# First norm of a decoder trunk: sum of squares on VectorE, first product tile stored unnormalised, norm worked out under the third tile

**Trace summary.** One profiled execution on the slowest core, in us unless ns is written; L12 is line 12 of the kernel. 1 busy time (PEld: TensorE's weight loads), 2 busy tenths in 40 slices (PEclk: granted clock), 3 DMA queues, 4 the chain that ended last, 5 costly groups with the idle time before them and its releaser, 6 DMA issues.

```text
span 2946.6 us, 42460 instructions
## 1 busy us (share of the span) xinstructions
PE 2881.2 (98%) x17576; PEld 2719.4 (92%) x17576; DVE 1201.1 (41%) x1460; ACT 695.5 (24%) x1206; POOL 168.7 (6%) x122
## 2 busy tenths in 40 slices
PE   7999999999999999999999999998999999999999
PEld 7879959978996999999999999975899999999999
DVE  6443444444344543333333345456543323333233
ACT  3231132123113322111221132135322211122111
POOL 3000000000000200000000012124220000000000
PEclk9999999999999999999999999999999999999999
DMA  3222141122113111111111112230011111111112
GB/s 130 72 101 63 33 143 61 47 97 76 61 55 120 40 51 43 47 43 46 46 43 46 46 43 77 68 89 15 22 43 47 43 47 43 47 46 46 43 46 77
DMA packets 91091, 173.20 MB, mean 59 GB/s; under 512 B 9792, under 2 KB 15168, under 8 KB 90304
## 3 DMA queue, kind: packets, MB, share of 16 engines
q1 hardware_dynamic: 89056, 166.10, 17.7%
q10 hardware_dynamic: 1920, 5.41, 0.8%
HBM read 142.54 MB, written 25.56 MB: 57 GB/s over the span
## 4 chain that ended last, share of the span: by engine, by line
PE 92%; DVE 4%; ACT 2%; issue 1%; DMA 0%; POOL 0%; ACTq 0%; SPq 0%; DVEq 0%
PE ps L1257 81%; PE ps L1399 2%; DVE wlo L831 1%; PE ps L1655 1%; PE ps L1405 1%; PE ps L1297 1%; PE ps L1394 1%; PE ps L1628 1%; PE ps L1639 1%; DVE s L935 1%; DVE hlo L839 1%; PE ps L1382 1%; ACT e_a L749 1%; PE ps L1367 1%; ACT o_tok L619 0%
## 5 line engine op out<-in xcount | busy, mean ns | idle before, releaser
L1257 PE MATMUL ps<-hhi,whi 128*128 128x352 f32 x3168 | 690.5, 326 | 20.7 <-DVE hlo L839 15.8
L1257 PE MATMUL ps<-hlo,whi 128*128 128x352 f32 x3168 | 687.0, 325 | 0.0
L1257 PE MATMUL ps<-hhi,wlo 128*128 128x352 f32 x3168 | 682.0, 324 | 0.0
L1257 PEld LDWEIGHTS ps<-hhi,whi 128*128 128x128 f32 x3168 | 538.3, 189 | 24.1 <-DVE hlo L839 17.0
L1257 PEld LDWEIGHTS ps<-hhi,wlo 128*128 128x128 f32 x3168 | 543.0, 189 | 0.0
L1257 PEld LDWEIGHTS ps<-hlo,whi 128*128 128x128 f32 x3168 | 540.9, 188 | 0.0
L831 DVE TENSOR_TENSOR wlo<-wraw,whi 128x512 fp32r<-128x512 f32 x424 | 337.6, 803 | 477.2 <-ACT whi L569 477.1
L569 ACT CAST whi<-wraw 128x512 fp32r<-128x512 f32 x424 | 261.0, 618 | 1103.6 <-PE ps L1257 1099.0
L869 DVE TENSOR_TENSOR x<-ps,x 128x1056 f32<-128x1056 f32 x168 | 210.9, 1256 | 541.6 <-PE ps L1257 541.5
L1257 PE MATMUL ps<-ahi,whi 128*128 128x352 f32 x1920 | 416.5, 325 | 2.1 <-DVE x L869 2.1
L1257 PE MATMUL ps<-alo,whi 128*128 128x352 f32 x1920 | 415.0, 324 | 0.0
(11 more groups left out here) (157 smaller groups left out, 1677.2 us busy)
## 6 DMA issues: line engine op xcount, KB each, us to landing
wraw<-in_weights SPq DMA_DIRECT2D x424, 256.0 KB, 2.6
s<-in_state_in SPq DMA_DIRECT2D x32, 512.0 KB, 3.7
out_state_s<-s SPq DMA_DIRECT2D x32, 512.0 KB, 2.8
zr<-z_a ACTq DMA_DIRECT2D x40, 132.0 KB, 2.4
x<-in_xT SPq DMA_DIRECT2D x8, 528.0 KB, 8.6
rope_tab<-in_tables SPq DMA_DIRECT2D x4, 1056.0 KB, 4.9
out_yT<-x SPq DMA_DIRECT2D x8, 528.0 KB, 2.7
out_state_p<-s_ret SPq DMA_DIRECT2D x4, 512.0 KB, 2.8
```

The lines of the kernel that those rows point to most:

```text
L1257: mm = pe.matmul(ps[:, 3 * (m % 2) + t, 0:TB], a[:, slot, w], b[:, s * KG + k, t * TB:(t + 1) * TB], start=(first and j == 0), stop=(last ...
```

**Old kernel.**

| what | before |
|---|---|
| device time, median of 3 runs | 2945.62 us (2945.57 to 2949.5) |
| profiled execution: its own time | 2948.39 us |
| profiled execution: span | 2946.6 us |
| busy PE / DVE / ACT / POOL | 2881.2 / 1201.1 / 695.5 / 168.7 us |
| chain that ended last | PE 92%, DVE 4%, ACT 2% |
| first 50 us, high part of a k tile on ACT (L575) | 1.17 us, the last one starts at 24.8 |
| first 50 us, square of a k tile on ACT (L579) | 1.07 us |
| DMA of a k tile of x | issued 0.75 to 7.7, landing 4.0 to 10.8 us after its issue |
| TensorE idle before k tiles 3, 4, 6 and 7 of the first products | 1.17, 3.11, 0.85, 1.67 us |

**Reference program.**

```python
def rms_norm(x, g):
    xf = x.astype(jnp.float32)
    y = xf * lax.rsqrt(jnp.mean(xf * xf, axis=-1, keepdims=True) + EPS)
    return (y * g.astype(jnp.float32)).astype(x.dtype)

def retention(h, s0, pos, w_in, w_out):        # h = rms_norm(x, norm_mix[0])
    proj = (h @ w_in).astype(jnp.float32)
    q = proj[..., :H * dk].reshape(B, T, H, dk)
    k = proj[..., H * dk:2 * H * dk].reshape(B, T, H, dk)
    ...
    q = rope(q, pos)
    k = rope(k, pos) * (dk ** -0.5)
    ...
```

**Change tried.**

- DVE adds up the squares of the first norm, after its eight low parts; POOL keeps the norms after that one. ACT first makes all eight high parts and then the eight squares.
- DVE copies tile 0 from PSUM to SBUF without the factor, and multiplies it by the factor in SBUF once that is there.
- TensorE makes the transposes that spread the factor between the two slabs of tile 2, where they stood ahead of tile 2.
- Slabs 4, 5 and 6 are split by ACT before the root, and by DVE before the norm; before, slab 4 was, and 5 and 6 came after.

```diff
@@ gpsimd
             pool.memset(q_sel[:, :], 0.0).then_inc(qsel_zero, 1)
-            sum_squares(0)
             sum_squares(1)
             sum_squares(2)
@@ scalar
             for k in range(DT):
                 act.wait_ge(x_in[k], 16)
-                gain_x(k, 0)
+                act.mul(hhi[:, k, :], x[:, k, :], cst[:, C_GAIN + k:C_GAIN + k + 1]).then_inc(h_hi, 1)
                 if k < 3:
                     split(0, -LEAD + 1 + k, -LEAD + 2 + k)
+            for k in range(DT):
+                if k >= 2:
+                    act.wait_ge(sum_done, k - 1)
+                act.activation(sq[:, k % 2, :], x[:, k, :], ACT.Square).then_inc(sq_done, 1)
@@ scalar, ret_head
-                split(quad, 1 if first else 0, 2)
+                split(quad, 1 if first else 0, 4)
                 if first:
                     roots(norm_use(0), D)
-                split(quad, 2, 8)
+                split(quad, 4, 8)
@@ vector
                 gain_x(k, 0)
                 if k < 3:
                     split(0, -LEAD + 1 + k, -LEAD + 2 + k)
+            dve.wait_ge(sq_done, 2)
+            dve.tensor_tensor(ssum[:, :], sq[:, 0, :], sq[:, 1, :], ALU.add).then_inc(sum_done, 2)
+            for k in range(2, DT):
+                dve.wait_ge(sq_done, k + 1)
+                dve.wait_ge(sum_done, k)
+                dve.tensor_tensor(ssum[:, :], ssum[:, :], sq[:, k % 2, :], ALU.add).then_inc(sum_done, 1)
@@ vector, ret_head
                 for m in range(4):
-                    split(quad, 1 if first and m == 0 else 2 * m, 2 * m + 2)
                     if first and m == 0:
+                        dve.wait_ge(slab_used, 3)
+                        dve.tensor_copy(blocks(tmp[:, 0, :]), bank_set(0)).then_inc(mt_free, 1)
+                        split(quad, 1, 4)
                         norm(0)
-
-                    read_normed(m, n + (3 if first and m == 0 else 2 * m + 2), tmp[:, m % 2, :])
+                        dve.wait_ge(mt_free, 1)
+                        dve.tensor_tensor(tmp[:, 0, :], tmp[:, 0, :], rst[:, :], ALU.mult).then_inc(first_normed, 1)
+                        dve.wait_ge(first_normed, 1)
+                    else:
+                        if not (first and m == 1):
+                            split(quad, 2 * m, 2 * m + 2)
+                        read_normed(m, n + 2 * m + 2, tmp[:, m % 2, :])
                     if m % 2:
                         rope(h, m // 2, mt)
@@ tensor, first_products
                     if k == KG + 1:
                         norm(0, -1)
                 mm.then_inc(slab_used, 1)
-                norm(0, 0)
@@ tensor, ret_head
                 for m in range(2 if first else 0, 8):
-                    product(m, mt + m, quad, 2 * m, 2, hhi, hlo)
+                    product(m, mt + m, quad, 2 * m, 2, hhi, hlo, None,
+                            (lambda s: s or norm(0, 0)) if first and m == 2 else None)
```

More of the change, by code:

```diff
@@ L231, in trunk @@
         rst_done = sem("rst_done")
+        first_normed = sem("first_normed")
         zq_done = sem("zq_done")
```

**Effect.** New time over old: 0.9963, so close to no change.

The changed kernel takes 2936.28 us, median of 7 runs (2930.75 to 2939.98), against 2948.19 us for the kernel before beside it (7 runs, 2945.57 to 2949.89). The ratio is 0.9963, with a 95% interval of 0.9953 to 0.9972: faster by 0.37%. The profiled execution took 2937.58 us, its span is 2935.8 us.

A forecast was written before the change was run, and what follows sets the result against it. TensorE was taken to be held up in the first 50 us by slow low parts and the norm ahead of tile 2. Tile 2 12.3 us earlier, 2.1 given back, net 10.1 off 2945.6: 2935.5 us, range 2932.5 to 2940.0.

The forecast's parts named there:

- main mechanism: First 50 us: without GpSimd's adds, VectorE's low parts cost 1.32 us, not 3.4, and stay ahead of TensorE (6.8 us idle).
- The sum of squares: Before tile 2: squares after all high parts, from about 19.7; seven VectorE adds of 1.3 us end near 32.2.
- The wait at the column sums: Before tile 2: TensorE wants the sum at 31.8 us, so 0.4 us of wait; tile 2 starts near 37.2.
- The price of the norm under the third tile: Between tile 2's slabs: the transposes and a short wait give back 2.1 us of the 12.3 us gained.
- VectorE's backlog: Norm, multiply, tile 1 and rotation run late on VectorE; next split ends near 56.3, tile 3's second slab wants it at 56.9.
- The fear that VectorE would be late slab after slab: Tiles 2 to 4: late slabs make TensorE wait repeatedly at low clock, ending at 2949 us; chance of slower 0.02.

**Why the prediction held, and where it was off.**

The prediction gave 2935.5 us (2932.5 to 2940.0) and faster with a chance of 0.88; measured were 2936.28 us, faster by 0.37%. Its main mechanism was right; two of its terms were mis-sized, and part of the close agreement is luck.

**The main cause, as predicted.** VectorE's low parts (the low halves of the split activations, one for each k tile) were slow because GpSimd added squares at the same time. In the kernel before, the low part of a k tile took 1.3 us without such an add and 3.5 us under one, and five of them took 15.00 us; with the adds gone they took 6.24. TensorE needs each of them for its next k tile, and its 6.8 us of waits between k tiles, with the stretch of low clock behind the longest, went away. With this part of the change alone the kernel took 2937.64 us against 2947.67 before, and the first 100 us were shorter by 7.6 of the 9.0 us that the whole change takes out of them. Four adds on GpSimd that nothing needed, put into the changed kernel, made a low part beside them 3.5 us again and made the first 100 us 9.2 us longer, 3.46 us of it in a wait for the sum of squares, whose adds on VectorE now came later. The Trainium skill, page "SBUF — State Buffer", section "SBUF: two separate sides", says that VectorE and GpSimd hold a shared pair of ports as an exclusive lock for a whole instruction, and that a VectorE operation with two SBUF inputs takes part in this against a GpSimd one that reads SBUF. The traces agree on both sides: a low part, with two inputs in SBUF, took 3.52 us in place of 1.3, which is 2.2 us more, as if it first stood out most of an add (2.47 us where GpSimd adds undisturbed); and a copy of the same size from PSUM, made while GpSimd was adding, took its usual 1.26 us.

**The sum of squares, nearly when predicted.** The squares behind all high parts and seven adds of 1.3 us were to end at 32.2 us; they ended at 32.02. This rests on the engine: with the same order but the adds on GpSimd they ended at 40.4, TensorE stood idle for 8.44 us, and the kernel took 2947.09 us against 2947.67, no gain. Whether the adds on VectorE would do as well with the old order, the squares between the high parts, was not tried.

**The wait at the column sums, mis-sized.** The column sums are 18 thin matmuls that add the squares up over the partitions. The step said 0.4 us of wait ahead of them and nothing behind it, and the third tile 28.2 us after the first matmul (37.2 less 9.00). It started after 30.1 us (38.62 less 8.54). The sum was ready within 0.2 us of its forecast, but TensorE had started 0.46 us earlier, and the column sums came 0.8 us later than the matmuls ahead of them allowed (0.63 us of this is idle time in the profile). Then, behind the wait and the thin column sums, its granted clock fell: four groups of three matmuls at the low pace, 0.88 us a group in place of 0.48, which cost about 1.5 us (the granted clock of 34.0 to 37.5 us reads 0.54, near the lower level of 1.2 GHz, after 1.00 from 14.4 to 34.0). With the column sums one k tile later TensorE didn't wait, the clock stayed at 1.00, and the first 100 us were 2.6 us shorter. That is the step that missed: the price of a short wait was taken as its length. That the wait brought the clock down is likely but not isolated, because moving the column sums changed their place too.

**The price of the norm under the third tile, set too high.** The prediction took off 2.1 us for the transposes that spread the norm, and a wait, between the third tile's two slabs; they took 1.56 (from 44.56 to 46.12). The move alone, with the adds left on GpSimd, gained 2.1 us in the first 100 us, and the kernel took 2943.34 us against 2947.67.

**VectorE's backlog, thin margin as predicted.** The next weight split was to end near 56.3 us, 0.6 us before the fourth tile's second slab wanted it at 56.9. It started at 56.27 and ended near 56.9, and TensorE came to that slab at 57.5: both were some 0.6 us later than forecast, and the margin held. The fear that VectorE would be late slab after slab didn't come true: from the third tile to the first transposes of v TensorE waits only for the spreading of the norm.

**The terms added up.** Forecast were 10.1 us; from the first matmul to the first transposes of v the kernel is 8.96 us shorter. The difference is the lost clock and the longer wait (1.9 us at the start of the third tile), less the cheaper spreading (about 0.5 us) and small differences. The medians differ by 11.9 us, more than either. So the close agreement of 2935.5 and 2936.28 us is in part luck: the forecast counted down from 2945.6 us, the median of three runs, while the kernel before took 2948.19 us beside the changed one; these 2.6 us, and the 1.1 us by which the first 100 us gained less than forecast, were made good by 2.9 us from outside that stretch. What is shown are the 9 us. In the profiled executions 0.46 us more is an earlier landing of the first weights. What follows the first 97 us took between 2845.3 and 2849.9 us in seven profiled executions of six variants and the kernel before, in no order that follows the changes. This scatter goes with the clock that TensorE was granted in a stretch of attention late in the kernel, which the change doesn't touch; the remaining 2.5 us or so between the medians are of its size, and aren't shown to be the change's.

**What to carry to other kernels.**

Look at the duration of one VectorE line in different stretches. Where an operation takes two or three times as long beside GpSimd work on SBUF, GpSimd isn't free help, and the time it takes from VectorE may stand on TensorE's path. Moving work to the engine that already feeds TensorE can still win. Here the moved work stood behind what TensorE needed next, and the sum still came within 1 us of TensorE's need. An operation that may have to wait is best put where its input is surely there: here the column sums, 1.46 us of matmuls later, made the first 100 us 2.6 us shorter. A gain of some us in a kernel of 2.9 ms is best measured between two landmarks close to the change.

**What the runs showed that was not expected.**

- A wait of 0.63 us in front of the thin column sums was followed by about four groups of matmuls at the low clock. In the kernel before, waits of 1.17 and 1.67 us between full matmuls weren't followed by any, nor was the gap of 3.5 us with the transposes in it ahead of the third tile. With only the sums moved to VectorE, TensorE came to the column sums at 31.54, just behind the last add and 0.24 us later than it could have, and the clock fell there too (0.52 from 34.0 to 36.5 us). Even the same wait differs: 3.11 us ahead of the fifth k tile was followed by a clock of 0.56 in the kernel before, and by 1.00 with the four needless adds on GpSimd. Why some waits cost and others didn't is open.
- The 18 matmuls of 128x2 for the column sums took 2.06 us at full clock, and 4.00 us at the low clock (0.50 to 0.52), after waits of 3.46 and 8.44 us: thin as they are, they follow the clock.
- GpSimd was slowed as well: in the kernel before an add took 22.07 / 7 = 3.15 us beside VectorE's low parts, and 2.47 us in later phases.
- The first 18 matmuls took 5.4 us in both kernels (0.88 us for each three), which is the pace of the low clock, although the granted clock of that stretch reads 1.00. At TensorE's start the pace of the matmuls tells more than that number.
